# Two products by token with norms by token, and convolution taps all on VectorE

### What does this kernel compute?

```python
h = rms_norm(x, norm_mix_pre)
u = h @ w_in
y_a = short_gated_conv_mixer(u_a, conv_a_w)            # 768 features, 3 taps
y_b = conformer_conv_mixer(u_b, ...)                   # 768 features, 31 taps, layer norm, silu
y_c = multiscale_pool_mixer(u_c, pool_w, pool_scale)   # 512 features
y = jnp.concatenate([y_a, y_b, y_c], axis=-1) @ w_out  # "out_2"
x = x + rms_norm(y, norm_mix_post)
h = rms_norm(x, norm_ffn_pre)
f = conv_gated_mlp(h, w_up, conv_w, conv_b, w_down)    # "up_2", "down_2"
x = x + rms_norm(f, norm_ffn_post)
return x
```

### Which lines change?

out_2 and down_2 are done in quarters of 512 output features. A tile of 128 tokens of the operand is stationary and 512 weight columns stream, so the result has tokens on partitions. The last three (out_2) or four (down_2) chunks are done for one token tile first and then for the other. The sums of squares come from ScalarE's accumulate output, one per token and quarter; the norm weight is a row broadcast over partitions, multiplied in on VectorE; the scaling by token is ScalarE's; TensorE turns the results back by transposes, and VectorE adds them from PSUM to `x`. out_2's rows are taken in the order pool, gated, conformer. ScalarE makes the first tap, VectorE the other 30 of all six tiles, some of them within out_2, and the layer norm moves into out_2. Output stores go to SyncE's queue, four of 512 KB.

```diff
-    ("out_2", 8, 2, KT, False, "act"), ("down_2", 8, 2, FT, False, "act"),
+    ("out_2", 4, 4, KT, True, "dve"), ("down_2", 4, 4, FT, True, "dve"),
+POOL_ROWS, CONF_ROWS, GATED_ROWS = (0, 1), (2, 3, 4), (5, 6, 7)
+OUT_2_CHUNKS = [(0, 0), (0, 1), (0, 5), (0, 6), (1, 0), (1, 1), (1, 5), (1, 6), (0, 7), (1, 7)] + [(2, r) for r in POOL_ROWS + GATED_ROWS]
+OUT_2_CHUNKS += [(h, r) for h in range(3) for r in CONF_ROWS] + [(3, r) for r in POOL_ROWS + GATED_ROWS + CONF_ROWS]
+DOWN_2_CHUNKS = [(h, r) for h in range(4) for r in range(FT // 2)]
+BY_TOKEN = {"out_2": 3, "down_2": 4}
...
 # GpSimd
-            for tap in range(1, CONF_TAPS):
-                pool.wait_ge(shared_ready, tap)
...
-                TT(acc[:, 4:6], acc[:, 4:6], hbuf[:, tap % 4], ALU.add).then_inc(shared_added, 1)
-            half_sums(GM["out_2"].first_evac)
+            pool.dma_start(w_row[0][:, :], row_dram[0].partition_broadcast(P)).then_inc(row_loaded, 16)
             sums(x, of_x(4))
-            half_sums(GM["down_2"].first_evac)
+            pool.dma_start(w_row[1][:, :], row_dram[1].partition_broadcast(P)).then_inc(row_loaded, 16)
...
 # ScalarE
-            def shared_taps(n):
...
+            def first_tap(pair):
+                for i in (2 * pair, 2 * pair + 1):
+                    nc.scalar.activation(acc[:, i], glu[:, i, 0:TOK], ACT.Identity, scale=pc("conv_b_w_2", i), bias=pc("conv_b_bias_2", i)).then_inc(first_taps, 1)
...
-            def last_y(g, turn):
...
-                for i in range(4):
-                    nc.scalar.activation(hbuf[:, i], results(parity, i), ACT.Square).then_inc(y_squared, 1)
-                for i in range(4):
-                    piece(1, i, parity)
-                root(5 + 2 * turn)
+            def y_square(g, turn, h, t):
...
+                nc.scalar.activation(y_sq[turn][:, t], ps[:, y_bank(g, h, t)], ACT.Square, accum_out=tok_sums[:, t, h:h + 1]).then_inc(y_squared, 1)
+            def y_scale(g, turn, t, pair, end):
...
+                y = y_tok[turn][:, t, pair * TOK:end * TOK]
+                nc.scalar.activation(y, y, ACT.Copy, scale=tok_rstd[:, t:t + 1]).then_inc(y_scaled[t], end - pair)
...
+            y_square(out_2, 0, 3, 1)
+            y_root(0, 1)
+            for pair, end in ((0, 1), (1, 2), (2, 4)):
+                y_scale(out_2, 0, 1, pair, end)
+            up_2_pair(0)
+            late_split(0)
+            up_2_pair(1)
...
 # VectorE
-            todo = [(pair, tap, 2 * pair + e) for pair in range(2) for tap in range(CONF_TAPS) for e in range(2)]
+            todo = [(pair, tap, 2 * pair + e) for pair in range(3) for tap in range(1, CONF_TAPS) for e in range(2)]
...
 # (beside the last gated block)
-                    if k < 7:
-                        some_taps(3)
-                    if k == 7:
-                        some_taps(len(todo))
-                    if k == 8:
-                        ln_centre()
...
+                    if k > 5:
+                        some_taps(4)
...
-            def y_to_x(name):
...
-                    for e in range(2):
-                        steps.inc(STT(hbuf[:, j % 4, e], yres[:, 2 * j + e], pc(name, 2 * j + e), rstd[:, 0], ALU.mult, ALU.mult))
-                    t = x[:, 2 * j:2 * j + 2]
-                    upd.inc(TT(t, hbuf[:, j % 4], t, ALU.add))
+            def y_weigh(g, turn, h, t):
...
+                cs = slice(h * BANK, (h + 1) * BANK)
+                TT(y_tok[turn][:, t, cs], ps[:, y_bank(g, h, t)], w_row[turn][:, cs], ALU.mult).then_inc(dve_evac, 1)
+            def add_y(turn, pair, pairs=1):
...
+                t = x[:, 2 * pair:2 * (pair + pairs)]
+                return TT(t, ps[:, bank:bank + pairs].rearrange("p b (e t) -> p (b e) t", e=2), t, ALU.add)
...
+            whole(out_2, (at_slot(SLOTS, lambda: gated_out(2)), at_slot(SLOTS + 1, lambda: gated_conv(2)), at_slot(SLOTS + 3, lambda: gated_low(2)),
+                          lambda n: some_taps(4) if n < 10 else None, at_slot(12, ln_centre), at_slot(14, ln_scale), at_slot(16, ln_low),
...
+            add_pair(0)
+            add_pair(1)
+            up_2_pair(0)
+            late_split(0)
...
 # TensorE
-            product(GM["out_2"], y_hi, y_lo, mixed, beside_out_2)
-            last_sums(5, 0)
-            product(GM["down_2"], g_hi, g_lo, each("down_2"))
-            last_sums(7, 1)
+            def product_tokens(g, hi, lo, chunks, ready, at=None):
...
+                        mm(out, hi[:, k, ts], w_hi[:, s, cs], first and e == 0, False)
+                        mm(out, hi[:, k, ts], w_lo[:, s, cs], False, False)
+                        last = mm(out, lo[:, k, ts], w_hi[:, s, cs], False, n == ends[h] and e == 1)
...
+            def turn_y(turn, j, t):
...
+                    last = nc.tensor.transpose(ps[:, bank, e * TOK + t * P:e * TOK + (t + 1) * P], y_tok[turn][:, t, f * P:(f + 1) * P], ident)
```

More of the change, by code:

```diff
@@ L59 @@
     ("up", 4, 22, KT, False, "dve"), ("down", 4, 4, FT, False, "x"), ("conf", 4, 3, KT, False, "dve"),
-    ("pool", 4, 1, KT, False, "dve"), ("gated", 6, 3, KT, False, "dve"), ("out_2", 8, 2, KT, False, "act"),
-    ("up_2", 4, 22, KT, False, "dve"), ("down_2", 8, 2, FT, False, "act"),
+    ("pool", 4, 1, KT, False, "dve"), ("gated", 6, 3, KT, False, "dve"), ("out_2", 4, 4, KT, True, "dve"),
+    ("up_2", 4, 22, KT, False, "dve"), ("down_2", 4, 4, FT, True, "dve"),
 ]
@@ L114 @@
     ("mem_o", 8, False), ("up", 8, False), ("down", FT, True), ("in_2", 8, False),
-    ("pool", 2, False), ("gated", 1, True), ("conf", 3, False), ("gated_on", 2, True), ("up_2", 8, False), ("down_2", FT, True),
+    ("pool", 2, False), ("gated", 3, True), ("conf", 3, False), ("up_2", 8, False), ("down_2", FT, True),
 ]
@@ L447, in two_sums, with y_bank, half_end, turn_banks @@
             return banks[:, :, 0:TOK], banks[:, :, TOK:2 * TOK]
+        def y_bank(g, h, t):
+            return 4 * ((g.first_block + h // 2) % 2) + 2 * (h % 2) + t
+        def half_end(g, chunks):
+            return [max(n for n, (of, _) in enumerate(chunks) if of == h) for h in range(4)]
+        def turn_banks(turn):
+            g = GM[("out_2", "down_2")[turn]]
+            last_two = [y_bank(g, h, t) for h in (2, 3) for t in range(2)]
+            return 2 * last_two if turn == 0 else [y_bank(g, h, t) for h in (0, 1) for t in range(2)] + last_two
         def tail(g, piece, at=None):
@@ L542, in _ @@
             half_blocks(GM["down"])
-            whole_chunks(GM["down"].end_chunk, GM["up_2"].first_chunk)
-            half_blocks(GM["up_2"])
-            whole_chunks(GM["up_2"].end_chunk, NCHUNK)
+            whole_chunks(GM["down"].end_chunk, GM["out_2"].first_chunk)
+            g = GM["out_2"]
+            for n, (h, rows) in enumerate(OUT_2_CHUNKS):
+                s = (g.first_chunk + n) % SLOTS
+                two = columns[:, g.first_chunk + KT * (h // 2) + 2 * rows:g.first_chunk + KT * (h // 2) + 2 * rows + 2]
+                sp.wait_ge(chunk_split, g.first_chunk + n - (SLOTS - 1))
+                sp.dma_start(raw[:, s].rearrange("p (c w) -> p c w", c=2), two[:, :, h % 2 * BANK:(h % 2 + 1) * BANK]).then_inc(raw_loaded[s], 16)
+            half_blocks(GM["up_2"])
+            half_blocks(GM["down_2"])
+            for q in range(4):
+                sp.wait_ge(y_added, q + 1)
+                sp.dma_start(A["out"][:, 4 * q:4 * q + 4], x[:, 4 * q:4 * q + 4]).then_inc(stored, 16)
+            sp.wait_ge(stored, 4 * 16)
         @block.gpsimd
@@ L629, in _ @@
             pool.dma_start(pw[:, :, :], A["pool_w"]).then_inc(pool_w_loaded, 16)
[L631 to L636 removed]
             pool.wait_ge(std_ready, STD_END[4])
[L638 to L640 removed]
+            pool.wait_ge(operand_ready, READY["pool"] + 2)
+            pool.dma_start(w_row[0][:, :], row_dram[0].partition_broadcast(P)).then_inc(row_loaded, 16)
             sums(x, of_x(4))
[L642 to L648 removed]
+            pool.wait_ge(chunk_used, GM["up_2"].end_chunk)
+            pool.dma_start(w_row[1][:, :], row_dram[1].partition_broadcast(P)).then_inc(row_loaded, 16)
         @block.scalar
@@ L977, in beside_conf @@
                     conf_gate(b - 1)
-            run_product(act, GM["conf"], split, nothing, by_slot(in_2_pair, SLOTS + 1, range(6, 8)), also=beside_conf)
-            shared = list(range(1, CONF_TAPS))
-            def shared_taps(n):
[L984 to L988, removed]
-                    for e in range(2):
[L990 to L994, removed]
+                if (b, k - 2) in CONF_AT:
+                    first_tap(b - 1)
+            def first_tap(pair):
+                act.wait_ge(conf_used, pair + 1)
+                for i in (2 * pair, 2 * pair + 1):
+                    nc.scalar.activation(acc[:, i], glu[:, i, 0:TOK], ACT.Identity, scale=pc("conv_b_w_2", i), bias=pc("conv_b_bias_2", i)).then_inc(first_taps, 1)
+            run_product(act, GM["conf"], split, nothing, by_slot(in_2_pair, SLOTS + 1, range(6, 8)), also=beside_conf)
```

(205 more changed lines are left out.)

173 lines of the change are left out of this document (86 added, 87 removed).

### What does the profiler show before the change?

One profiled execution on the slowest core, in us unless ns is written; L12 is line 12 of the kernel. 1 busy time (PEld: TensorE's weight loads), 2 busy tenths in 40 slices (PEclk: granted clock), 3 DMA queues, 4 the chain that ended last, 5 costly groups with the idle time before them and its releaser, 6 DMA issues.

```text
span 2762.5 us, 47112 instructions
## 1 busy us (share of the span) xinstructions
PE 2686.8 (97%) x18110; PEld 2474.7 (90%) x18110; DVE 1798.8 (65%) x2093; ACT 1323.2 (48%) x1603; POOL 247.5 (9%) x181
## 2 busy tenths in 40 slices
PE   8999999999999999999999999799799999999997
PEld 8999899889999888888888889799788888889996
DVE  6676456555545677777764467996677777775444
ACT  4543364464434555555543344544355555554332
POOL 4001200001101100000001231601200000000100
PEclk9999999999999999999999999899899999999998
DMA  7545455545435565555555555355355566555552
GB/s 244 187 157 183 139 182 168 168 165 192 163 122 171 175 189 189 189 189 187 188 189 184 189 185 179 115 177 182 117 179 185 189 189 189 189 189 183 179 186 103
DMA packets 189152, 485.28 MB, mean 176 GB/s; under 512 B 15021, under 2 KB 15029, under 8 KB 188752
## 3 DMA queue, kind: packets, MB, share of 16 engines
q1 hardware_dynamic: 187216, 474.02, 52.8%
q0 software_dynamic: 1792, 9.17, 0.9%
HBM read 481.02 MB, written 2.11 MB: 175 GB/s over the span
## 4 chain that ended last, share of the span: by engine, by line
PE 91%; DVE 6%; ACT 1%; issue 1%; DMA 0%; SPq 0%; ACTq 0%; POOL 0%; DVEq 0%
PE ps L1736 91%; DVE w_lo L1075 2%; DVE op L1121 1%; DVE acc L1550 1%; ACT w_hi L661 1%; DVE hbuf L1706 1%; DVE x_res L1709 0%; DMA raw<-in_weights 0%; ACT op L696 0%; SPq L508 0%; ACT hbuf L1048 0%; ACT yres L1040 0%; ACT L686 0%; DVE mq L1093 0%; DVE rstd L1105 0%
## 5 line engine op out<-in xcount | busy, mean ns | idle before, releaser
L1736 PE MATMUL ps<-op,w_hi 128*128 128x256 f32 (+1 forms) x7232 | 1699.4, 329 | 48.0 <-DVE op L1121 28.5
L1075 DVE TENSOR_TENSOR w_lo<-raw,w_hi 128x1024 fp32r<-128x1024 f32 x900 | 1124.7, 1253 | 866.0 <-ACT w_hi L661 865.1
L661 ACT ACTIVATE w_hi<-raw 128x1024 fp32r<-128x1024 f32 x900 | 950.3, 1059 | 1165.1 <-PE ps L1736 1148.7
L1736 PE MATMUL ps<-op,w_lo 128*128 128x256 f32 x5024 | 1182.8, 281 | 0.0
L1736 PEld LDWEIGHTS ps<-op,w_hi 128*128 128x128 f32 x7232 | 1126.5, 192 | 55.0 <-issue 32.8
L1736 PEld LDWEIGHTS ps<-op,w_lo 128*128 128x128 f32 x5024 | 957.9, 191 | 125.8
L1736 PE MATMUL ps<-g,w_hi 128*128 128x256 f32 (+1 forms) x2112 | 474.8, 319 | 0.0
L1736 PE MATMUL ps<-g,w_lo 128*128 128x256 f32 x1408 | 340.0, 282 | 0.0
L1736 PEld LDWEIGHTS ps<-g,w_hi 128*128 128x128 f32 x2112 | 326.1, 188 | 0.0
L1736 PEld LDWEIGHTS ps<-g,w_lo 128*128 128x128 f32 x1408 | 264.3, 188 | 32.4
L1736 PE MATMUL ps<-w_hi,op 128*128 128x512 f32 x512 | 163.5, 394 | 0.0
(11 more groups left out here) (257 smaller groups left out, 1534.1 us busy)
## 6 DMA issues: line engine op xcount, KB each, us to landing
raw<-in_weights SPq DMA_DIRECT2D x900, 512.0 KB, 4.2
x_res<-in_x SPq DMA_DIRECT2D x8, 256.0 KB, 7.6
mem_x<-in_mem POOLq DMA_DIRECT2D x1, 2048.0 KB, 8.6
x_res<-in_x POOLq DMA_DIRECT2D x1, 2048.0 KB, 9.8
out_x<-x_res POOLq DMA_DIRECT2D x8, 256.0 KB, 2.3
rel_rev<-rel_dram POOLq DMA_DIRECT2D x1, 1024.0 KB, 6.0
hg_con<-in_hg_consts POOLq DMA_DIRECT2D x1, 576.0 KB, 7.4
par<-in_params POOLq DMA_DIRECT2D x1, 538.0 KB, 7.0
```

What stands on the lines that cost most here:

```text
L661: nc.scalar.activation(w_hi[:, s], raw[:, s], ACT.Copy).then_inc(hi_rounded, 1)
L1075: TT(w_lo[:, s], raw[:, s], w_hi[:, s].bitcast(F32), ALU.subtract).then_inc(chunk_split, 1)
L1736: return nc.tensor.matmul(out, lhsT, rhs, start=start, stop=stop, skip_group_check=True)
```

### How fast was the old version?

| what | value |
|---|---|
| median of 3 runs | 2764.8 us (2764.6 to 2765.83) |
| the profiled execution, its time | 2764.3 us |
| its span in the trace | 2762.5 us |
| mean granted clock of TensorE | 0.991 of full speed |
| PE busy | 2686.8 us, 97%, 18110 matmuls |
| DVE busy | 1798.8 us, 65% |
| ACT busy | 1323.2 us, 48% |
| POOL busy | 247.5 us, 9% |
| w_lo split on DVE (L1075) | 900 times, mean 1253 ns |
| w_hi rounding on ACT (L661) | 900 times, mean 1059 ns |
| conformer tap on DVE (L1550), 128x256 | 120 times, mean 603 ns |
| the same operation and size in the feed-forward (L1453) | 2 x 176 times, mean 479 ns |

### What was expected?

The prediction took TensorE to bound the kernel nearly everywhere. Its terms, products 22, passage 10, end 12 and taps 10 us, summed to 54 us off, so 2711 us, range 2692 to 2736.

### Did it help?

The kernel now needs 1.7% less time.

The kernel after took 2718.8 us (median of 4 runs, 2716.4 to 2720.3), the kernel before 2765.3 us in the same comparison: ratio 0.9828, 95% interval 0.9816 to 0.984, 46.5 us less. The profiled execution took 2719.8 us, its span is 2718.0 us, its mean granted clock 0.995 of full speed. PE is busy for 98% of the span, POOL for 179.5 us where it was 247.5.

The account below looks back on a forecast made before the run.

Parts of the forecast that it names:

- Taps: Pool stage: without GpSimd's 30 shared taps TensorE's 17 us loss mostly goes; net 10 us off.
- from 603 towards 479 ns: Pool stage: time of one tap on VectorE should fall this far without GpSimd.
- a new wait on the layer norm: Last gated block and first out_2 chunks: 60 more taps, nearly 30 us, on VectorE delay the layer norm; 5 us lost.
- Products: out_2 and down_2: 12 wide matmuls replace 24 narrow per chunk, 2.70 for 2.88 us; about 22 us off 32 + 88 chunks.
- the 225 ns a wide matmul: Early window with both forms: 33.3 us left for 148 matmuls of 512 columns, applied to out_2 and down_2.
- Passage from out_2 to up_2: TensorE works 29.2 of 47 us there; GpSimd sums, reciprocal and two weighted multiplies per pair go; 10 us off.
- about 3.4 us per pair instead of about 5: Between out_2 and up_2: VectorE's time per pair after work is removed and transposes and three late splits come.
- The end: After the last product, 24.6 us: square, root, scaling, transposes, four adds and store should take about 12; 12 us off.

### Why was the prediction right in the total and wrong in several of its terms?

The total was forecast as 54 us less (2711 us, range 2692 to 2736) and measured as 46.5 us less. The main causes of the measured gain are three: VectorE is free of GpSimd's additions (with the taps shared again, the kernel took 21.8 us more), the two norms by token leave less to do between the products and at the end (11.4 and 13.5 us in the trace), and the products are faster (16 us by rate, of which the new form alone shows 7 to 8). Of this, 15.7 us were given back by two small copies that the forecast did not see. That the total came within 7.5 us is in part luck: the taps gained 10 us more than forecast and the copies cost 15 that were not in the sum.

- **Taps, forecast 10 us less.** The mechanism was right, the size too small. With the sharing put back alone the kernel took 2740.6 us against 2718.8 us. From the last glu product to the end of out_2 the trace has 24.7 us less, about 4.4 of which are faster products (32 chunks at 0.136 us), so 20 us are the taps'. The forecast took off 5 us for a new wait on the layer norm; TensorE waited 1 us on the splits and 0.8 us on an operand in out_2. Nor was the tap merely to fall "from 603 towards 479 ns": 603 ns was a mean over taps with and without GpSimd's company. While GpSimd adds, a tap takes three times as long, 1500 ns against 476, shown with 30 additions that nobody waits for put on GpSimd (2747.6 us). The Trainium skill, on the page "SBUF — State Buffer", section "Who interferes with whom", says that a VectorE instruction with two SBUF inputs contends with a GpSimd instruction that reads SBUF, because its second input comes through a read interface that the two engines share, and calls the shared pair of ports an exclusive lock. The trace agrees: beside the additions a tap gets longer by 1.02 us and a split of a chunk by 1.07 us, so about the same whatever their own length (476 and 1219 ns), as if each waited out one GpSimd instruction.
- **Products, forecast 22 us less.** The direction was right, the size too large. The step that failed is the 225 ns a wide matmul, read by difference from an early stage and carried over: in down_2 the step is 228.4 ns, so a chunk gains 0.136 us, and 120 chunks 16 us by rate. With only the form of the products changed in the kernel before, the step was 233.8 ns and the gain 7.0 us. So about half of the 16 us is not shown to come from the form. Between the narrow form (2 x 119.85 = 239.7 ns) and these there is so little that a few ns a matmul decide the term. What separates 233.8 from 228.4 ns is open. The order in which the token tiles take turns was tried and changes nothing (2718.6 us, the same 228.4 ns). The form alone is not it: where only the form was changed, an early product of the same form and code, with another operand, ran at 223.9 ns. Untested is the operand's place in memory: the kernel after has it 96 bytes further on, and in down of the first block, which the diff does not touch, matmuls on an operand of the same region were 2.0% closer together too (173.0 ns for 176.5), 4.6 us that no term had.
- **Passage from out_2 to up_2, forecast 10 us less.** The size was right: 11.4 us less from the end of out_2 to the last scaling in up_2. One step of it failed, that VectorE would need about 3.4 us per pair instead of about 5: from pair to pair it is 4.3 us where it was 4.6. The larger part came ahead of the pairs, where ScalarE's squares and copies out of PSUM and a reciprocal of 1.76 us are gone: the first pair is added 2.6 us after out_2 instead of 9.6. Now the pairs are held by VectorE's add, two remainders of the rounded operand and a late split. The remainders have become longer (median 1258 ns for 478) in a passage where GpSimd sums `x` at the same time; that GpSimd is the cause here too was not tested apart.
- **The end, forecast 12 us less.** Right: 24.6 us became 11.1. Most of that is work removed: with one chunk by token instead of four, which takes most of the overlap away, the end took 13.2 us and the kernel 2717.6 us, the same. What the overlap gains was paid ahead of the end: the four chunks wait for all four splits, 2.6 us, before the first of them starts, and the granted clock in that stretch is 0.90. So down_2 itself gained 7.0 us in the trace and not the 11.9 of its 88 chunks by rate.
- **The row copies, not in the forecast.** The diff's two copies of the norm weights looked like 16 KB of traffic in a stage that the change leaves alone. By the code they go out as single elements of 4 bytes; a weight chunk behind them landed after 20.5 us instead of about 4.4, TensorE waited 12.2 us and went on at a lower clock. With the weights read as ready rows the kernel took 2703.1 us, 15.7 us less. This is the step that failed by omission. In the traces the terms are -20.3 us (taps), -16.3 (products), -11.4 (passage), -13.5 (end) and +14.8 (copies). With -4.6 in down of the first block, +4.9 for what down_2 lost ahead of its last chunks, and 1.9 us of other differences up to the last glu product, they make the -44.5 us between the spans. The Trainium skill, on the page "DMA: Bandwidth & Descriptors", section "Issuing engines are not separate DMA queues", says that transfers started by different engines run on the same 16 DMA engines and interleave. The trace agrees: the copies were issued by GpSimd, the late chunk by SyncE.

### What carries over to other kernels?

A preparation step that moves a few KB can cost more than a product's new form gains: look at how a copy is cut and at what streams past it, not only at its bytes. Here a copy of 1 MB on the same queue cost no wait, two of 8 KB cost 15 us; that the cut into single elements did it is likely and not tested. Work taken off a busy VectorE and given to GpSimd can come back as longer VectorE instructions; compare the duration of one and the same instruction with and without GpSimd beside it before counting it as help. A rate read in one stage is not a price for another stage when the gain is the small difference of two rates. And compare the stages whose work a diff leaves alone as well: here they held the largest loss and a gain of 4.6 us.

### What did the runs show of the hardware?

- Two DRAM-to-DRAM copies of 8 KB, by the code cut into 4-byte elements, held a 512 KB load on another engine's queue for 20.5 us; the DMA engines were 75% busy in that stretch and moved 82 GB/s, against 195 GB/s at 60% without the copies. Beside a 1 MB load on the same GpSimd queue the 512 KB loads landed after 4.3 us.
- VectorE's multiply-add with two SBUF inputs (128x256) went from 476 to 1500 ns, its subtraction of 128x1024 from 1219 to 2286 ns, beside independent GpSimd additions of 128x512 (1501 ns).
- Wide matmuls of the same shape ran at 223.9, 228.4 and 233.8 ns, all with TensorE always busy and a granted clock of 1.00: the first and the last in one kernel with the same code and different operands. The cause stays open; the operand's place in memory is a candidate that no run tested.
